# First phase of a two-block kernel: the order of the token loads, the modulation chunks and the first score pairs

## What was changed

The loads of ctx and x move from ScalarE's queue to the head of SyncE's, ahead of all weights. The order of the chunks and the ring slots that they use change. On TensorE the transposes of the tokens come before the modulation chunks, two W_B chunks go between the K/V and the Q projections, one behind Q, two behind the first two score pairs, and three behind W_U; the score pairs 0 and 1 go ahead of the W_U projection (the gated product), with their row maxima, softmax and diagonals. The normalisation of the convolution goes behind the softmax of these pairs. The banks of PSUM that Q, its transposes and W_B use change with it, and wo_att is loaded after the last W_B chunk.

```diff
--- before.py
+++ after.py
@@ -255,8 +255,8 @@
         w_out = A["w_out"].rearrange("(c p) n -> p c n", p=P)
 
         W_A, W_B, W_KV, W_Q, W_GB, W_GC, W_U = range(7)
-        order = [(W_A, 0, 0), (W_A, 1, 1), (W_A, 2, 2), (W_A, 3, 3), (W_KV, 0, 4), (W_Q, 0, 5), (W_GB, 0, 0), (W_B, 0, 1), (W_B, 1, 2),
-                 (W_GC, 0, 3), (W_B, 2, 5), (W_U, 0, 0), (W_B, 3, 1), (W_B, 4, 2), (W_B, 5, 3), (W_B, 6, 5), (W_B, 7, 0)]
+        order = [(W_A, 0, 0), (W_A, 1, 1), (W_A, 2, 2), (W_A, 3, 3), (W_KV, 0, 4), (W_Q, 0, 5), (W_B, 0, 0), (W_B, 1, 1),
+                 (W_GB, 0, 2), (W_B, 2, 3), (W_GC, 0, 0), (W_U, 0, 1), (W_B, 3, 5), (W_B, 4, 3), (W_B, 5, 2), (W_B, 6, 0), (W_B, 7, 5)]
         columns = {W_KV: (512, 256), W_Q: (0, 512), W_GB: (768, 512), W_GC: (1280, 512), W_U: (1792, 512)}
         freed = {W_Q: ("qkv_psum", 6), W_GB: ("gbgc_psum", 4), W_GC: ("gbgc_psum", 8), W_U: ("u_psum", 4)}
         freed_mod = {W_A: 1, W_B: 5}
@@ -357,6 +357,8 @@
 
         @block.sync
         def _(sp):
+            sp.dma_start(ctxrow, A["ctx"].rearrange("b (t p) d -> p (b t) d", p=P)).then_inc(S["ld_ctx"], 16)
+            sp.dma_start(xrow, A["x"].rearrange("b (t p) d -> p (b t) d", p=P)).then_inc(S["ld_x"], 16)
             for kind, i, s in order:
                 prior = before_it[kind, i]
                 if prior is not None:
@@ -373,7 +375,7 @@
                     sp.dma_start(chunk(kind, i), w_in[:, :, first:first + width]).then_inc(w_full[s], 16)
             sp.wait_ge(S["u_psum"], CV)
             sp.dma_start(wo_conv, w_out[:, CV:2 * CV, :]).then_inc(w_full[4], 16)
-            sp.wait_ge(S["mod_psum"], 11)
+            sp.wait_ge(S["mod_psum"], 12)
             heads = A["w_out"][0:512, :].rearrange("(g j d) n -> g d j n", g=2, j=4)
             for gg in range(2):
                 sp.dma_start(wo_att[64 * gg:64 * gg + 64], heads[gg]).then_inc(w_full[5], 16)
@@ -525,9 +527,7 @@
         def _(a):
             a.dma_start(crow[:, 0, :], A["c"].rearrange("b (p c) -> p (b c)", c=KD)).then_inc(S["ld_c"], 16)
             a.dma_start(crow[:, 1, :], A["c_ctx"].rearrange("(p c) -> p c", c=KD)).then_inc(S["ld_c"], 16)
-            a.dma_start(ctxrow, A["ctx"].rearrange("b (t p) d -> p (b t) d", p=P)).then_inc(S["ld_ctx"], 16)
             a.dma_start(consts, A["consts_a"]).then_inc(S["ld_consts"], 16)
-            a.dma_start(xrow, A["x"].rearrange("b (t p) d -> p (b t) d", p=P)).then_inc(S["ld_x"], 16)
             a.preload_act_table_set("silu_and_others")
 
 
@@ -588,18 +588,13 @@
             for t in range(2, 4):
                 a.wait_ge(S["qkv_psum"], t + 3)
                 a.activation(qk[:, t, 0:512].rearrange("p (j g d) -> p g j d", g=2, j=4),
-                             PS[:, t + 2, :].rearrange("p (g j d) -> p g j d", g=2, j=4), ACT.Copy).then_inc(S["qkv_evac"], 1)
+                             PS[:, t, :].rearrange("p (g j d) -> p g j d", g=2, j=4), ACT.Copy).then_inc(S["qkv_evac"], 1)
                 head_sumsq(t)
 
             for m in range(8):
                 a.wait_ge(S["gbgc_psum"], m + 1)
                 dst = gbT[:, m, :] if m < 4 else vTc[:, m - 4, 1:TOK + 1]
                 a.activation(dst, PS[:, 6 + m % 2, 0:TOK], ACT.Copy).then_inc(S["gbgc_evac"], 1)
-
-            a.wait_ge(S["conv_ready"], 1)
-            a.activation(sqT, yT, ACT.Square).then_inc(S["convsq_done"], 1)
-            a.wait_ge(S["convms_psum"], 1)
-            inv_root(flat(sqT), flat(PS[:, 6:8, :]), P, 1.0).then_inc(S["convsd_done"], 1)
 
             def softmax_rows(p):
 
@@ -620,6 +615,10 @@
 
             softmax_rows(0)
             softmax_rows(1)
+            a.wait_ge(S["conv_ready"], 1)
+            a.activation(sqT, yT, ACT.Square).then_inc(S["convsq_done"], 1)
+            a.wait_ge(S["convms_psum"], 1)
+            inv_root(flat(sqT), flat(PS[:, 6:8, :]), P, 1.0).then_inc(S["convsd_done"], 1)
             for p in range(N_PAIRS):
                 a.wait_ge(S["pT_psum"], p + 1)
                 a.activation(pT[:, p % 2, 1, :], PS[:, 5, :], ACT.Copy).then_inc(S["pT_evac1"], 1)
@@ -861,8 +860,32 @@
 
             v.wait_ge(S["qkT_psum"], 3)
             for t in range(TT):
-                v.tensor_copy(qT[:, :, P * t:P * t + P], shaped(PS[:, 2 + t, :], 4, P))
-            v.tensor_copy(kT, PS[:, 4, :]).then_inc(S["qkT_ready"], 1)
+                v.tensor_copy(qT[:, :, P * t:P * t + P], shaped(PS[:, t, :], 4, P))
+            v.tensor_copy(kT, PS[:, 2, :]).then_inc(S["qkT_ready"], 1)
+
+            def row_max(p):
+
+                two = slice(2 * p, 2 * p + 2)
+                v.wait_ge(S["s_psum"], p + 1)
+                v.reduce_max(mx[:, two], PS[:, s_bank(p):s_bank(p) + 2, :], AX)
+                v.drain()
+                v.tensor_scalar(negmax[:, two], mx[:, two], -HD ** -0.5, None, ALU.mult).then_inc(S["negmax_ready"], 1)
+
+            def divided(p):
+
+                v.wait_ge(S["p_ready"], 2 * p + 2)
+                v.reciprocal(precip[:, 2 * p:2 * p + 2], psums[:, 2 * p:2 * p + 2])
+                if p >= 2:
+                    v.wait_ge(S["pT_psum"], p - 1)
+                v.drain()
+                for gg in range(2):
+                    last = v.tensor_scalar(diag[:, p % 2, gg, :], ident, precip[:, 2 * p + gg:2 * p + gg + 1], None, ALU.mult)
+                last.then_inc(S["diag_ready"], 1)
+
+            for p in range(2):
+                row_max(p)
+            for p in range(2):
+                divided(p)
 
             for m in range(CV):
                 v.wait_ge(S["gbgc_evac"], CV + m + 1)
@@ -880,44 +903,21 @@
             v.wait_ge(S["ld_rows"], 112)
             v.wait_ge(S["mod_psum"], 12)
             for half in range(2):
-                v.tensor_tensor(modB[:, 4 * half:4 * half + 4, :], shaped(PS[:, half, :], 4, P), bias[:, 4 * half:4 * half + 4, :],
+                v.tensor_tensor(modB[:, 4 * half:4 * half + 4, :], shaped(PS[:, 4 + half, :], 4, P), bias[:, 4 * half:4 * half + 4, :],
                                 ALU.add).then_inc(S["modB_rows"], 1)
-            v.wait_ge(S["convsd_done"], 1)
-            for m in range(CV):
-                last = v.scalar_tensor_tensor(mixT[:, CV + m, :], yT[:, m, :], V["conv_out_g"][:, m:m + 1], sqT[:, m, :],
-                                              ALU.mult, ALU.mult)
-            last.then_inc(S["conv_done"], 1)
-
-
-            def row_max(p):
-
-                two = slice(2 * p, 2 * p + 2)
-                v.wait_ge(S["s_psum"], p + 1)
-                v.reduce_max(mx[:, two], PS[:, s_bank(p):s_bank(p) + 2, :], AX)
-                v.drain()
-                v.tensor_scalar(negmax[:, two], mx[:, two], -HD ** -0.5, None, ALU.mult).then_inc(S["negmax_ready"], 1)
-
-            def divided(p):
-
-                v.wait_ge(S["p_ready"], 2 * p + 2)
-                v.reciprocal(precip[:, 2 * p:2 * p + 2], psums[:, 2 * p:2 * p + 2])
-                if p >= 2:
-                    v.wait_ge(S["pT_psum"], p - 1)
-                v.drain()
-                for gg in range(2):
-                    last = v.tensor_scalar(diag[:, p % 2, gg, :], ident, precip[:, 2 * p + gg:2 * p + gg + 1], None, ALU.mult)
-                last.then_inc(S["diag_ready"], 1)
-
-            row_max(0)
-            row_max(1)
-            divided(0)
             for p in range(N_PAIRS):
-                if p + 1 < N_PAIRS:
+                if 1 <= p < N_PAIRS - 1:
                     divided(p + 1)
                 v.wait_ge(S["pT_psum"], p + 1)
                 v.tensor_copy(pT[:, p % 2, 0, :], PS[:, 4, :]).then_inc(S["pT_evac0"], 1)
                 if p + 2 < N_PAIRS:
                     row_max(p + 2)
+                if p == 1:
+                    v.wait_ge(S["convsd_done"], 1)
+                    for m in range(CV):
+                        last = v.scalar_tensor_tensor(mixT[:, CV + m, :], yT[:, m, :], V["conv_out_g"][:, m:m + 1], sqT[:, m, :],
+                                                      ALU.mult, ALU.mult)
+                    last.then_inc(S["conv_done"], 1)
 
             v.wait_ge(S["ld_rowmods"], 48)
             v.scalar_tensor_tensor(scale_pc, scale_pc, 1.0, norm2_pc, ALU.add, ALU.mult)
@@ -1290,7 +1290,6 @@
                     last = pe.transpose(PS[:, bank, rows * i:rows * i + rows], s, ident[0:rows, 0:rows])
                 return last
 
-            pe.wait_ge(S["ld_consts"], 16)
             def modulate(c, w, groups, bank):
 
                 for n in range(groups):
@@ -1310,7 +1309,7 @@
             def modulate_B(k):
 
                 chunk_landed(pe, W_B, k)
-                modulate(k, chunk(W_B, k), 8, 0).then_inc(S["mod_psum"], 1)
+                modulate(k, chunk(W_B, k), 8, 4).then_inc(S["mod_psum"], 1)
 
             def xn_T(i):
 
@@ -1322,15 +1321,16 @@
                     transposes(4 + n % 4, [xn[:, i % 2, P * c:P * c + P] for c in range(4 * h, 4 * h + 4)])\
                         .then_inc(S["xnT_psum"], 1)
 
+            pe.wait_ge(S["ld_consts"], 16)
+            xn_T(0)
+            xn_T(1)
```

(57 more changed lines are left out.)

## What the kernel has to compute

```python
sh1, sc1, gt1, sh2, sc2, gt2 = modulation(c, w_mod, b_mod)      # silu(c) @ w_mod + b_mod, 6 x 1024
csh1, csc1, *_ = modulation(c_ctx, w_mod, b_mod)
hx = rms_norm(x, norm1_g) * (1.0 + sc1) + sh1
hc = rms_norm(ctx, norm1_g) * (1.0 + csc1) + csh1
qx, kx, vx, bx, cx, ux = in_proj(hx, w_in, q_norm_g, k_norm_g)   # h @ w_in, q and k normed per head
qc, kc, vc, bc, cc, uc = in_proj(hc, w_in, q_norm_g, k_norm_g)
qx = apply_axial_rope(qx, cos, sin); kx = apply_axial_rope(kx, cos, sin)
k_all = jnp.concatenate([kc, kx], axis=1); v_all = jnp.concatenate([vc, vx], axis=1)
ax = latent_attention(qx, k_all, v_all)
convx = short_conv(bx, cx, ux, conv_w)                           # bx * conv3(cx * ux)
x_new = x + gt1 * merge_out(ax, convx, attn_out_g, conv_out_g, w_out)
hx2 = rms_norm(x_new, norm2_g) * (1.0 + sc2) + sh2
x_new = x_new + gt2 * hier_moe(hx2, w_group, w_router, w_gate, w_up, w_down)   # 32 experts, top 2
```

## The kernel as it stood

| what | value |
|---|---|
| median of 3 runs | 1667.3 us (1666.49 to 1667.4) |
| the profiled execution | 1664.59 us, span 1662.8 us |
| PE busy | 1330.5 us, 80% of the span |
| DVE, ACT, POOL busy | 303.8, 161.6, 40.5 us |
| HBM traffic | 269 GB/s over the span |

### One profiled run, no edit

One profiled execution on the slowest core, in us unless ns is written; L12 is line 12 of the kernel. 1 busy time (PEld: TensorE's weight loads), 2 busy tenths in 40 slices (PEclk: granted clock), 3 DMA queues, 4 the chain that ended last, 5 costly groups with the idle time before them and its releaser, 6 DMA issues.

```text
span 1662.8 us, 21453 instructions
## 1 busy us (share of the span) xinstructions
PE 1330.5 (80%) x9492; PEld 821.8 (49%) x9492; DVE 303.8 (18%) x744; ACT 161.6 (10%) x320; POOL 40.5 (2%) x80
## 2 busy tenths in 40 slices
PE   3997977655566655555555999999999999999998
PEld 2685543222222222222222776788444687788843
DVE  1324341111111111111112122222111100200001
ACT  3202210000000000000001123210010200100000
POOL 2101000000000000000000100000000000000000
PEclk9998999878888777877888899999999999999999
DMA  9669549999999999999999432224242344444441
GB/s 350 249 254 307 214 181 433 427 434 427 435 427 433 429 432 432 429 433 427 434 427 413 167 135 102 102 102 152 102 152 101 117 137 151 152 152 152 152 152 50
DMA packets 86579, 447.24 MB, mean 269 GB/s; under 512 B 3916, under 2 KB 35824, under 8 KB 72064
## 3 DMA queue, kind: packets, MB, share of 16 engines
q1 hardware_dynamic: 83712, 439.10, 66.2%
q10 hardware_dynamic: 1552, 5.84, 0.9%
q0 software_dynamic: 1264, 1.55, 0.3%
HBM read 445.41 MB, written 1.06 MB: 269 GB/s over the span
## 4 chain that ended last, share of the span: by engine, by line
issue 87%; PE 8%; DMA 2%; DVE 1%; ACT 1%; POOL 1%; POOLq 0%; ACTq 0%; DVEq 0%
PE PS L1372 3%; DMA mem<-in_x 2%; PE PS L1351 2%; PE PS L1299 1%; PE PS L1439 1%; PE PS L1418 1%; DMA mem<-in_w_mod 1%; ACT mem L611 0%; PE PS L1428 0%; PE PS L1290 0%; PE PS L1399 0%; DVE mem L896 0%; POOL mem L463 0%; POOL mem L500 0%; POOLq L489 0%
## 5 line engine op out<-in xcount | busy, mean ns | idle before, releaser
L1530 PE MATMUL PS<-mem 128*32 128x384 f32 x2048 | 233.3, 623 | 199.2 <-DMA mem<-in_w_up 193.8
L1530 PEld LDWEIGHTS PS<-mem 128*32 128x32 f32 x2048 | 74.5, 137 | 351.1 <-DMA mem<-in_w_up 207.7
L1571 PE MATMUL PS<-mem 128*128 128x256 f32 (+1 forms) x768 | 174.9, 388 | 0.8 <-DVE mem L1099 0.8
L1571 PEld LDWEIGHTS PS<-mem 128*128 128x128 f32 x768 | 146.5, 192 | 25.6 <-DVE mem L1099 1.2
L1285 PE MATMUL PS<-mem 128*128 128x512 f32 x320 | 139.4, 593 | 1.0 <-DVE mem L1190 1.0
L1841 PE MATMUL PS<-mem 128*128 128x256 f32 x640 | 138.3, 379 | 0.0
L1841 PEld LDWEIGHTS PS<-mem 128*128 128x128 f32 x640 | 121.5, 190 | 16.5
L1538 PE MATMUL PS<-mem 128*32 128x256 f32 x1536 | 89.5, 381 | 47.2 <-DVE mem L1053 47.2
L1285 PEld LDWEIGHTS PS<-mem 128*128 128x128 f32 x320 | 60.2, 190 | 75.2 <-issue 73.5
L1538 PEld LDWEIGHTS PS<-mem 128*32 128x32 f32 x1536 | 47.5, 110 | 96.1 <-issue 35.3
L1051 DVE TENSOR_TENSOR mem<-mem,PS 128x192 f32<-128x192 f32 x32 | 11.3, 354 | 398.0 <-ACT mem L651 398.0
(11 more groups left out here) (296 smaller groups left out, 1063.2 us busy)
## 6 DMA issues: line engine op xcount, KB each, us to landing
mem<-in_w_gate SPq DMA_DIRECT2D x32, 3072.0 KB, 28.6
mem<-in_w_up SPq DMA_DIRECT2D x32, 3072.0 KB, 35.5
mem<-in_w_down SPq DMA_DIRECT2D x32, 3072.0 KB, 39.1
mem<-in_w_in SPq DMA_DIRECT2D x26, 2048.0 KB, 7.8
mem<-in_w_mod SPq DMA_DIRECT2D x12, 2048.0 KB, 13.6
mem<-in_w_ffn_in SPq DMA_DIRECT2D x22, 1024.0 KB, 6.6
mem<-in_w_ffn_out SPq DMA_DIRECT2D x5, 2048.0 KB, 7.9
mem<-in_w_ret_out SPq DMA_DIRECT2D x4, 2048.0 KB, 7.9
```

The costliest lines, as they stand in the source:

```text
L1530: last = mm(PS[32 * gg:32 * gg + 32, 2 * h + 1, 0:384], xTe[:, h, c, :], slots[:, 3 * h:3 * h + 2, o:o + 192], start=c == 0, stop=c == KD ...
L1571: last = mm(PS[:, bank, off:off + n], w[:, c, col:col + P], rhs(c), start=c == 0, stop=c == KD - 1, skip_group_check=True)
```

## On the chip

The changed kernel takes 1645.66 us, the median of 4 runs (1644.09 to 1649.99), against 1667.26 us. The profiled execution took 1646.40 us, its span 1644.6 us, 18.2 us less than the span before. The profiled execution before (1664.59 us) was 2.7 us under its median and this one 0.7 over, so places in the two traces lie closer together than the times do.

The account below looks back on a forecast made before the run. TensorE's program order was taken to set the time where the change acts, with a DMA-bound expert weight stream behind it. Gains of 8 + 14.5 less 4.5 us leave 18 us: 1649 us, range 1643 to 1656.

Parts of the forecast that it names:

- The step that carries a gain to the end: Expert weight stream, 422 GB/s, DMA queues 99% busy: starts when TensorE frees slots, so earlier attention comes off one for one.
- The head: Start of the K/V projection: with tokens first on the weight queue it moves from 47.63 to 39.7 us, 8 us gained.
- the clock: Ahead of the K/V projection: TensorE works in short bursts, so the projection may start below full clock, costing 1 us.
- The tail: End of the phase: most waits and slow runs at the last chunk and first probability turn go, 14.5 us gained.
- The costs: Set against the gains: convolution work in the score pairs, a late chunk, and a lower clock, 4.5 us together.
- The 2 us for the convolution's root: First score pairs: the convolution's root and product now fall into them, costing 2 us.
- The 1 to 2 us for a late chunk between K/V and Q: Between the K/V and Q projections: an early chunk may come late, costing 1 to 2 us.
- The way to a slower kernel: Five 2 MB chunks before work that did not wait: each 5 us late, 25 us of waits, about 1670 us; slower 0.03.

## Looking back

### Why the prediction was right, and where its terms were off

The forecast was 1649 us with a range of 1643 to 1656, built as 8 us from an earlier start of the K/V projection plus 14.5 us of waits in the tail of the phase less 4.5 us of new cost, 18 us in all. Measured were 1645.66 us against 1667.26 us, 20.7 us saved (18.0 to 23.5).

**The main cause.** TensorE's fixed order waited for data at two places, ahead of the experts: for x at the head, and for the last modulation chunk and the first softmax behind the last projection. The change takes these waits away; at the head TensorE waits for the weight chunks instead, for 7.8 us in all. With the token loads alone moved ahead of the weights the kernel saved 5.5 us (3.7 to 7.3); with everything but that, 13.5 us (10.8 to 16.3); the two make 19.0 of the 20.7 us. Of the second part the moved score pairs are the larger share: put back behind the last chunks, with the tokens and the spread chunks kept, they brought back a 6.74 us wait of TensorE for VectorE's diagonals and 8.5 to 9.7 us of time. What the spread chunks give was taken only as the remainder, some 5.5 us.

**The step that carries a gain to the end held.** The prediction said that the experts' weights stream at the limit of DMA, so that whatever is gained before comes off the end one for one. From the first load of a weight slot that an expert had freed (the reload) to the first load of the second block the eight profiled executions, of all the kernels timed here, took 643.1 to 644.8 us, though that load came anywhere from 218.22 to 241.61 us. With the whole change it moved from 241.61 to 224.96 us, 16.7 us, and the span shrank by 18.2 us; the 1.5 us between the two came up behind the reload and are not explained.

**The head: 8 us expected, 5.7 us at the start of the K/V projection and less behind it.** The landing time was well read: from the K/V weights' landing at 37.6 us I had put the chunk ahead of them at 35 and the projection at 39.7, and with the tokens alone moved that chunk ran at 34.56 and the projection at 39.32, 8.3 us sooner than before. In the changed kernel's first profile, though, the projection started at 41.90 and its first 64 products took 16.93 us, where they took about 14 before, so that some 2.8 us were left at their end. The term that was mis-sized is the clock, for which 1 us had been set aside: against the same kernel with TensorE kept busy, it cost 5.5 us in this profile and 3.2 in a second one. The granted clock shows it. By stretch (start:end, us, busy (x) of TensorE, its weight loads, VectorE, ScalarE and GpSimd, granted clock, DMA share, GB/s), the changed kernel:

```profile
24.00:35.00 11.00, 5.51 (x126) 4.68 (x117) 1.33 (x4) 0.74 (x4) 0.00 (x0) 0.80 1.02 401
35.00:42.00 7.00, 4.86 (x69) 3.81 (x69) 1.28 (x9) 1.31 (x3) 0.00 (x0) 0.50 1.08 406
42.00:48.00 6.00, 6.00 (x15) 4.81 (x16) 2.01 (x7) 3.32 (x7) 0.00 (x0) 0.52 0.99 422
48.00:59.00 11.00, 11.00 (x59) 9.43 (x61) 1.55 (x6) 2.09 (x9) 1.79 (x4) 1.00 1.04 413
```

The same with seven filling products (of 128x512, their results not used) in TensorE's idle times:

```profile
24.00:35.00 11.00, 10.49 (x166) 6.57 (x170) 1.34 (x4) 0.00 (x0) 0.00 (x0) 1.00 1.01 404
35.00:42.00 7.00, 5.72 (x75) 4.34 (x67) 3.30 (x14) 3.93 (x8) 0.00 (x0) 1.00 1.08 399
42.00:48.00 6.00, 6.00 (x30) 5.28 (x29) 1.26 (x5) 2.22 (x8) 1.10 (x3) 1.00 1.02 427
```

The chunk that ran at 29.86 us, behind an idle wait of 4.23 us for its weights, began at the granted clock 1.00 and fell to 0.50, 1.2 GHz, at 30.7 us; there the clock stayed until 47.7 us, with more idle waits between the bursts. Kept busy through the same waits TensorE stayed at 2.4 GHz, the last chunk ahead of the projection took 1.95 us instead of 3.64, the 64 products 14.05 instead of 16.93, and their end came 5.5 us earlier (53.27 instead of 58.76). Data that came late is ruled out as the cause of the long products, since the filled kernel has the same loads and nearly the same DMA share (1.01 to 1.08 beside 0.99 to 1.08). In time the filling products are worth 4.6 us by medians on one chip (1646.95 to 1642.32), with intervals of the ratios that just touch. The Trainium skill, "TensorE: Matmul & The Clock Gate", section "HAM oscillation — how this bites in real kernels", describes this pattern, bursts of products with DMA waits between them after which the next burst starts at the lower clock. The traces agree: in the changed kernel's second profile the chunk behind a wait of 3.38 us ran at 0.50 from its start (3.64 us), in the first the clock fell 0.8 us into the chunk behind the 4.23 us wait.

**Why the tokens came so late before.** On ScalarE's queue x landed 28.6 us after its issue, at 31.7 us, while SyncE's queue moved 8 MB of weights; at the head of the weights it landed in 8.2 us, and the K/V weights behind all these bytes landed at 37.6 us before and 37.9 after. So the load was not slow, it shared the DMA engines with weights of which the first were used at 23.88 us. The Trainium skill, "DMA: Bandwidth & Descriptors", section "Queues, rings and completion order", says that each DMA engine goes round between the queues that have work, packet by packet. The trace of the kernel before agrees. From 4 to 18.7 us, while both queues had work (queue, packets, MB, share of the engines; q1 is SyncE's, q10 ScalarE's):

```profile
q1 hardware_dynamic: 530, 4.08, 69.2%
q10 hardware_dynamic: 534, 1.15, 21.0%
```

The turns were even in packets and not in bytes: the weights' packets held 7.7 KB on average and those on ScalarE's queue 2.2, so ScalarE's queue got 1.15 MB beside 4.08.

**The tail: 14.5 us expected, 13.5 us measured for everything but the tokens.** Both waits went, that of 4.17 us for the last chunk's weights and that of 6.66 us for the first diagonals, and with them most of the slow turn of the probabilities behind the second (3.78 us, now 1.95 in one profile and 2.56 in the other). The 13.5 us include what the clock cost there at the head, where the 64 products of the projection took 15.69 us. A gap of 2.07 us appeared inside the last chunk, for which the profile names nothing that was waited for; it was there with 0.67 to 2.43 us in every kernel with the moved pairs. It goes with a place in TensorE's program and not with the work there: in all six profiles of the changed kernel and its variants it stands behind 1115 or 1116 products of TensorE, with the filling products counted, and with the pairs put back it falls between score products (1.35 us). A gap of that kind was there before too, 0.93 us behind 860 products. What it is stays open.

**The costs: 3 to 4 of 4.5 us were not paid.** The 2 us for the convolution's root among the first score pairs did not show: the second turn starts 3.1 us behind the first, where it started 4.8 us behind it before (139.70 less 136.58, 155.67 less 150.84), and from the first turn to the reload it is 88.4 us, where it was 90.8. The 1 to 2 us for a late chunk between K/V and Q were not paid: TensorE goes from K/V to the two modulation chunks and on to Q without a wait (58.76 and 62.40 us). The tokens alone gave 5.5 us where 8 less 1 for the clock were forecast, the rest of the change 13.5 where 14.5 less 3.5 were; that these misses go opposite ways is luck, and it is why the total came out closer than its terms.

**The way to a slower kernel** supposed five chunks, each 5 us late, in front of work that did not wait before, for 1670 us; that figure set only the gains of 22.5 us against the 25 and left the other costs out. It did not happen: from the K/V projection to the first turn TensorE's list of waits has no DMA at all.

### What to carry to other kernels

When a phase ends in a stage bound by DMA, go through the timeline of the engine whose order leads to it, and for each wait ask whether other work that is ready could stand in its place; here the gains of such moves added up. Put the small loads that everything starts from ahead of the bulk, not on a second queue beside it: here that brought x in after 8.2 us instead of 28.6. And where waits are only moved to a place ahead of dense work, look at the granted clock behind them: here products of no use in the idle times saved some 4.6 us, with intervals that just touch.

### What the runs showed of the hardware

The price of the clock at the head differed between executions of one program: the same 64 products of the K/V projection took 16.93 us in one profile of the changed kernel and 15.74 in the other, with the last chunk ahead of them at 3.64 us in both. With the score pairs put back, which leaves the head as it is, the chunk took 1.95 us and the products 15.74. With the idle times filled the products took 14.05 us in both profiles. The clock also fell at a later place now and then: the first expert's gate and up products took 7.06 us at a granted clock of 0.76 in one profile of the filled kernel and 5.37 at 1.00 in the other, 1.7 of the 2.7 us between their first reloads (220.93 and 218.22 us).

Two queues with work at once took even turns in packets, 530 and 534, and so uneven shares in bytes, 4.08 and 1.15 MB.
